# Weights of a decoder step loaded and split two chunks at a time

## The chip, the cores and the metric

The kernel runs on one core of a Trainium2 chip. The metric is the device time of one execution in microseconds (us), and the time given for a kernel is the median over its runs.

## What is computed

One inference step of a decoder of two layers, for a prompt of 256 positions and for 8 sample sequences of one position, together 264 columns of 2048 channels. In each layer:

```
z = rmsnorm(x) @ w_in                       # 2048 -> 11 * 512
A: conv31(a_v * sigmoid(a_g)) -> layernorm -> silu
B: b_b * conv3(b_c * b_x)
C: conv4 -> RG-LRU recurrence, times gelu(c_g)
D: rotary q, k; chunkwise retention with carried state; per-head norm; silu gate
x = x + concat(A, B, C, D) @ w_out          # 2048 -> 2048
h2 = rmsnorm(x)
x = x + (silu(conv3(h2 @ w_ffn_gate)) * (h2 @ w_ffn_up)) @ w_ffn_down   # 2048 -> 5632 -> 2048
```

The outputs are a final rmsnorm of x and the new states of all convolutions, the recurrence and the retention. Everything is float32.

## The kernel before

Every weight matrix is cut on the host into chunks of 128 x 1024 float32 (512 KB, eight blocks of 128 x 128). A layer has 384 chunks, both layers 768, and all engines go through them in one order. I call them c0, c1 and so on. They pass through a ring of RING = 6 slots in three stages:

- SyncE's queue loads a chunk into `raw` (L216). It waits for `lo_made`: the chunk that had the slot must have been split.
- ScalarE makes the high part `wh`, a rounded copy in the matmul's fp32r format (L227, in `hi`). It waits for the load and for `chunk_used`: TensorE must be through with the chunk six places back.
- VectorE makes the low part `wl = raw - wh` (L711, in `lo`). It waits for `hi_made`.

TensorE waits for `lo_made` once per chunk and then does three matmuls for each block (L501 to L503: high x high, high weight x low activation, low weight x high activation), so 24 per chunk, and signals `chunk_used`.

The first 11 groups of 8 chunks of a layer are the input projection, 4 are the output projection, then gate, up and down groups alternate over 11 blocks of the MLP. Groups `gate` and `up` have four tiles of two chunks each; the down part has eight chunks, and in each of them two tiles are added to x by VectorE (L1079, `down_pair`), to which TensorE comes back two chunks later.

ScalarE and VectorE do all the other arithmetic too, each in one fixed program order. On VectorE, `lows_to(n)` splits chunks up to count n; it stands after the taking of each tile out of PSUM (`take`, `gate_tile`, `up_tile`, `down_pair`) with n = the count of chunks that are done at this tile + LEAD, and ahead of the mixer steps that hang on the same tile (the table `after`). `done(p)` is the count at which tile p is complete. On ScalarE a table `plan` of small steps is worked off between the `hi` calls: a step of tile p comes after `hi` of chunk done(p) + 5. TensorE has its own table `hooks` of mixer matmuls after given tiles.

Places that the prediction speaks of: the retention states (`s_new`, L895 on VectorE, and `read_state`, L620 on TensorE, after tiles 26 and 27); the decay of the recurrence (`h_decay`, L385 and L388 on ScalarE, and `b_square`, L946 to L955 on VectorE, tiles 36 to 38); the output projection's first group (c88 to c95 of a layer, whose first tile is complete at count 93, L1035); the last down group of a layer, which waits for the low part of the hidden tiles (`h_low`, L1074) and is followed, in the first layer, by the split of x for the next layer (L231, L751) and the sums of squares (L758 to L769).

Of the kernel before, what the change touches and what calls it, by code (L numbers as in the profile page):

```python
# [47 lines left out]
LEAD = 5  # L48
# [52 lines left out]
def hybrid_step(nc, x_in, w_in_all, par_in, sa_in, wg_in, sr_in, wf_in, fs_in, gains_in, tab_in,  # L101
                y_out, par_out, sa_out, rp_out, rs_out, fs_out, fp_out):
    ctx = ExitStack()
    with ctx:
# [65 lines left out]
        raw_loaded = [sem(f"raw_loaded{i}") for i in range(RING)]  # L170
# [24 lines left out]
        @block.sync  # L195
        def _(sync):
            def load_x(n):
                sync.dma_start(x[:, 4 * n:4 * n + 4, :], x_in[:, 4 * n:4 * n + 4, :]).then_inc(x_loaded[n], 16)

            def load_first(i):  # L200
                sync.dma_start(raw[:, i, :], w_in_all[i, :, :]).then_inc(raw_loaded[i], 16)

            load_x(0)
            load_x(1)
            load_first(0)
            load_first(1)
            load_x(2)
            load_first(2)
            load_x(3)
            load_first(3)  # L210
            sync.dma_start(tab[:, :], tab_in).then_inc(tab_loaded, 16)
            load_first(4)
            load_first(5)
            for c in range(RING, ALL):
                sync.wait_ge(lo_made, c + 1 - RING)
                sync.dma_start(raw[:, c % RING, :], w_in_all[c, :, :]).then_inc(raw_loaded[c % RING], 16)  # L216
# [3 lines left out]
        def _(act):  # L220
            def hi(c):

                i = c % RING
                act.wait_ge(raw_loaded[i], (c // RING + 1) * 16)

                act.wait_ge(chunk_used.sem, c + 1)
                act.activation(wh[:, i, :], raw[:, i, :], ACT.Copy).then_inc(hi_made, 1)  # L227
# [31 lines left out]
            for kk in range(KT):  # L259
                act.wait_ge(x_loaded[kk // 4], 16)  # L260
                split_x(kk, lambda t: gains[:, 0, t:t + 1])
                if kk == 7:
                    hi(0)
# [5 lines left out]
            for l in range(DEPTH):  # L269
# [171 lines left out]
                for n in range(RING, 8 * G_LOOP):  # L441
                    hi(l * CHUNKS + n)
                    while plan and done(plan[0][0]) + LEAD <= n:
                        plan.pop(0)[1]()
# [260 lines left out]
        def _(dve):  # L705
            tt, stt = dve.tensor_tensor, dve.scalar_tensor_tensor

            def lo(i, made):

                dve.wait_ge(hi_made, made)  # L710
                tt(wl[:, i, :], raw[:, i, :], wh[:, i, :].bitcast(F32), ALU.subtract).then_inc(lo_made, 1)  # L711
# [3 lines left out]
            def lows_to(end):  # L715

                nonlocal n_lo
                while n_lo < min(end, ALL):
                    n_lo += 1
                    lo((n_lo - 1) % RING, n_lo)  # L720
# [51 lines left out]
            for kk in range(KT):  # L772
                dve.wait_ge(x_loaded[kk // 4], 16)
                split_x(-1, KT, kk, lambda t: gains[:, 0, t:t + 1])
                if kk == 7:
                    lows_to(1)
# [6 lines left out]
            for l in range(DEPTH):  # L783
# [305 lines left out]
                gate_conv(0, lambda: lows_to(n_lo + 1))  # L1089
# [4 lines left out]
                for blk in range(1, NBLK):  # L1094
# [7 lines left out]
                    gate_conv(blk * 4, lambda: lows_to(n_lo + 1))  # L1102
# [155 lines left out]
```

## Time and profile before

| | |
|---|---|
| median of 3 runs | 2437.76 us (2436.48 to 2439.02) |
| the profiled execution | 2436.67 us, its span 2434.9 us |
| TensorE matmul busy | 2342.9 us, 96% of the span |
| VectorE busy | 1663.8 us, 68% |
| ScalarE busy | 983.9 us, 40% |
| mean granted TensorE clock | 0.98 of full |
| moved by DMA | 426.06 MB, 175 GB/s over the span |

The span is what the profiler saw from the first to the last instruction; the execution's own time is 1.8 us longer. Busy shares are means over stages that differ: in the MLP TensorE is never idle, in the mixer stage of each layer it is.

### The profile page before, as it was taken

Reading aid. Unit: us, or ns where it says so; the run is one execution under the profiler, and the core shown is the slowest. Engines: PE = TensorE matmul, PEld = TensorE weight load, DVE = VectorE, ACT = ScalarE, POOL = GpSimd, SP = SyncE. Lnnn points to the kernel's source line nnn. Section 1 sums busy time; section 2 is a strip of 40 time slices with the busy share of each in tenths; the row PEclk is TensorE's granted clock in tenths of the full one; section 3 lists DMA queues with packets and bytes.
Section 4 is the critical chain, followed back from the end, with each engine's and each line's share of the span. In section 5 each row is a group of like instructions: output and inputs, shape, how many; then the busy total and the mean of one; then the engine's idle time right before and its main releaser. Section 6 shows DMA issues by size and latency. Waiting matters only on the chain.

```text
span 2434.9 us, 44179 instructions
## 1 busy us (share of the span) xinstructions
PE 2342.9 (96%) x18842; PEld 2319.8 (95%) x18842; DVE 1663.8 (68%) x2612; ACT 983.9 (40%) x1074; POOL 0.2 (0%) x4
## 2 busy tenths in 40 slices
PE   7998989999999999999999899899999999999996
PEld 7987989999999999999999889899999999999996
DVE  7895676666666666666779937766666666666665
ACT  5332544444344334443453326344334433333442
POOL 0000000000000000000000000000000000000000
PEclk9998999999999999999999979999999999999998
DMA  7544446555555555555564434555555555555551
GB/s 262 180 156 138 150 136 205 179 189 169 189 182 180 184 184 183 181 171 189 178 204 162 164 121 157 168 182 181 184 185 181 173 181 188 182 178 190 182 182 72
DMA packets 118948, 426.06 MB, mean 175 GB/s; under 512 B 15456, under 2 KB 15712, under 8 KB 118752
## 3 DMA queue, kind: packets, MB, share of 16 engines
q1 hardware_dynamic: 111312, 405.80, 50.4%
q10 hardware_dynamic: 7440, 17.44, 2.0%
q8 instruction: 149, 2.44, 0.4%
q14 instruction: 47, 0.39, 0.0%
HBM read 413.71 MB, written 9.48 MB: 174 GB/s over the span
## 4 chain that ended last, share of the span: by engine, by line
PE 86%; DVE 9%; DVEq 3%; ACT 1%; issue 1%; DMA 0%; ACTq 0%
PE bank L501 28%; PE bank L502 28%; PE bank L503 27%; DVE av L738 3%; DVE wl L711 2%; DVEq L739 1%; PE bank L620 1%; DVEq L896 1%; PE bank L613 1%; PE bank L631 0%; PE bank L648 0%; DVE q L948 0%; DVE q L951 0%; ACT xh L231 0%; DVE x L1129 0%
## 5 line engine op out<-in xcount | busy, mean ns | idle before, releaser
L227 ACT ACTIVATE wh<-raw 128x1024 fp32r<-128x1024 f32 x768 | 812.9, 1062 | 1304.2 <-PE bank L503 1282.0
L501 PE MATMUL bank<-xh,wh 128*128 128x264 f32 x4224 | 1215.5, 288 | 39.2 <-DVE wl L711 39.2
L502 PE MATMUL bank<-xl,wh 128*128 128x264 f32 x4224 | 1207.3, 286 | 0.0
L503 PE MATMUL bank<-xh,wl 128*128 128x264 f32 x4224 | 1206.1, 286 | 0.0
L711 DVE TENSOR_TENSOR wl<-raw,wh 128x1024 fp32r<-128x1024 f32 x768 | 916.9, 1220 | 34.3 <-ACT wh L227 7.9
L501 PEld LDWEIGHTS bank<-xh,wh 128*128 128x128 f32 x4224 | 806.7, 191 | 48.7 <-DVE wl L711 29.6
L502 PEld LDWEIGHTS bank<-xl,wh 128*128 128x128 f32 x4224 | 807.0, 191 | 0.4
L503 PEld LDWEIGHTS bank<-xh,wl 128*128 128x128 f32 x4224 | 802.7, 190 | 0.0
L501 PE MATMUL bank<-mh,wh 128*128 128x264 f32 x1920 | 547.2, 285 | 8.6 <-DVE ml L1074 5.3
L502 PE MATMUL bank<-ml,wh 128*128 128x264 f32 x1920 | 547.0, 285 | 0.0
L503 PE MATMUL bank<-mh,wl 128*128 128x264 f32 x1920 | 544.4, 284 | 0.0
L501 PEld LDWEIGHTS bank<-mh,wh 128*128 128x128 f32 x1920 | 362.8, 189 | 9.4 <-issue 5.6
L502 PEld LDWEIGHTS bank<-ml,wh 128*128 128x128 f32 x1920 | 362.6, 189 | 0.0
L503 PEld LDWEIGHTS bank<-mh,wl 128*128 128x128 f32 x1920 | 361.8, 188 | 0.0
L1079 DVE TENSOR_TENSOR x<-x,bank 128x264 f32<-128x264 f32 x352 | 135.1, 425 | 123.7 <-PE bank L503 123.7
L1046 DVE TENSOR_TENSOR q<-bank,rs 128x264 f32<-128x264 f32 x88 | 38.0, 432 | 243.8 <-PE bank L503 243.8
L738 DVE SCALAR_TENSOR_TENSOR av<-u,par,av 128x255 f32<-128x255 f32 (+29 forms) x240 | 96.4, 464 | 2.7
L738 DVE SCALAR_TENSOR_TENSOR k<-q,wf,k 128x255 f32<-128x255 f32 (+1 forms) x176 | 73.1, 478 | 0.0
L1069 DVE TENSOR_TENSOR v<-k,tmp 128x264 f32<-128x264 f32 x44 | 19.1, 434 | 76.1 <-ACT k L255 73.9
L1035 DVE TENSOR_TENSOR x<-x,bank 128x264 f32<-128x264 f32 x32 | 13.7, 428 | 71.7 <-PE bank L503 71.7
L1065 DVE TENSOR_TENSOR std<-bank,rs 128x264 f32<-128x264 f32 x44 | 18.9, 429 | 25.1 <-PE bank L503 25.1
L1074 DVE TENSOR_TENSOR ml<-v,mh 128x264 fp32r<-128x264 f32 x88 | 35.3, 426 | 0.0
(183 smaller groups left out, 717.0 us busy)
## 6 DMA issues: line engine op xcount, KB each, us to landing
raw<-in_weights SPq DMA_DIRECT2D x768, 512.0 KB, 4.1
x<-in_x_in SPq DMA_DIRECT2D x4, 528.0 KB, 6.2
out_y<-x ACTq DMA_DIRECT2D x4, 528.0 KB, 2.7
s_own<-in_ret_state ACTq DMA_DIRECT2D x4, 512.0 KB, 5.8
k<-in_ret_state ACTq DMA_DIRECT2D x4, 512.0 KB, 4.5
out_new_ret_sample<-s_own ACTq DMA_DIRECT2D x4, 512.0 KB, 3.3
out_new_ret_sample<-k ACTq DMA_DIRECT2D x4, 512.0 KB, 4.6
dg<-in_ffn_state ACTq DMA_DIRECT2D x2, 528.0 KB, 3.7
```

What stands on the lines that cost most here:

```text
L227: act.activation(wh[:, i, :], raw[:, i, :], ACT.Copy).then_inc(hi_made, 1)
L501: pe.matmul(out, w_hi, rh, start=first, stop=False)
L502: pe.matmul(out, w_hi, rl, start=False, stop=False)
L503: return pe.matmul(out, w_lo, rh, start=False, stop=last)
L613: i = pe.matmul(bank[:, 4 + c, :], kv8[:, 0, h, :], vd_v[:, 4 * c:4 * c + 4, :].rearrange("p b v -> p (b v)"), start=True, stop=True)
L620: i = pe.matmul(bank[:, 6, h * B + b:h * B + b + 1], states(h)[:, b, :], q[:, h, SEQ + b:SEQ + b + 1], start=True, stop=True)
L711: tt(wl[:, i, :], raw[:, i, :], wh[:, i, :].bitcast(F32), ALU.subtract).then_inc(lo_made, 1)
L738: stt(dst[:, m, n:SEQ], src[:, m, 0:SEQ - n], weight(m, j), dst[:, m, n:SEQ], ALU.mult, ALU.add)
L739: i = dve.drain()
L1046: tt(q[:, m, :], bank[:, m, 0:T], rs[:, :], ALU.mult).then_inc(bank_empty.sem, 1)
L1074: tt(hl[:, m, :], v[:, m, :], hh[:, m, :].bitcast(F32), ALU.subtract).then_inc(S["h_lo"].sem, 1)
L1079: i = tt(x[:, 2 * j + n, :], x[:, 2 * j + n, :], bank[:, 4 + 2 * (j % 2) + n, 0:T], ALU.add)
```

## The change

Loads, high parts and low parts are made for two neighbouring chunks (even, odd) in one instruction. The six slots stay, used as three pairs with one load semaphore each; the first six loads stay single. `hi` does nothing for an even chunk and both for an odd one; `lows_to` makes a pair when both of it are asked for. LEAD on VectorE goes from 5 to 6; ScalarE's table keeps its 5 as a literal. At the start the split of chunk 0 at `kk == 7` falls away, and in the MLP's `gate_conv` the three calls between the taps, which made one low part each, ask for the pair up to count 16 of the block.

```diff
-LEAD = 5
+LEAD = 6
...
-        raw_loaded = [sem(f"raw_loaded{i}") for i in range(RING)]
+        raw_loaded = [sem(f"raw_loaded{i}") for i in range(RING // 2)]
...
-            for c in range(RING, ALL):
-                sync.wait_ge(lo_made, c + 1 - RING)
-                sync.dma_start(raw[:, c % RING, :], w_in_all[c, :, :]).then_inc(raw_loaded[c % RING], 16)
+            for c in range(RING, ALL, 2):
+                i = c % RING
+                sync.wait_ge(lo_made, c + 2 - RING)
+                sync.dma_start(raw[:, i:i + 2, :], w_in_all[c:c + 2, :, :].rearrange("a p n -> p a n")).then_inc(raw_loaded[i // 2], 16)
...
             def hi(c):
 
-                i = c % RING
-                act.wait_ge(raw_loaded[i], (c // RING + 1) * 16)
+                if c % 2 == 0:
+                    return
+                i = c % RING - 1
+                act.wait_ge(raw_loaded[i // 2], (c // RING + 2) * 16)
 
                 act.wait_ge(chunk_used.sem, c + 1)
-                act.activation(wh[:, i, :], raw[:, i, :], ACT.Copy).then_inc(hi_made, 1)
+                act.activation(wh[:, i:i + 2, :], raw[:, i:i + 2, :], ACT.Copy).then_inc(hi_made, 2)
...
-                if kk == 7:
-                    hi(0)
                 if kk == 11:
                     hi(1)
...
-                    while plan and done(plan[0][0]) + LEAD <= n:
+                    while plan and done(plan[0][0]) + 5 <= n:
...
-                tt(wl[:, i, :], raw[:, i, :], wh[:, i, :].bitcast(F32), ALU.subtract).then_inc(lo_made, 1)
+                tt(wl[:, i:i + 2, :], raw[:, i:i + 2, :], wh[:, i:i + 2, :].bitcast(F32), ALU.subtract).then_inc(lo_made, 2)
...
-                while n_lo < min(end, ALL):
-                    n_lo += 1
-                    lo((n_lo - 1) % RING, n_lo)
+                while n_lo + 2 <= min(end, ALL):
+                    n_lo += 2
+                    lo((n_lo - 2) % RING, n_lo)
...
-                gate_conv(0, lambda: lows_to(n_lo + 1))
+                gate_conv(0, lambda: lows_to(c0 + G_GATE0 * 8 + 16))
...
-                    gate_conv(blk * 4, lambda: lows_to(n_lo + 1))
+                    gate_conv(blk * 4, lambda: lows_to(cb + 16))
```

How the instructions stand on the engines shows at three places. On VectorE, around tile 26 of a layer (the take of `cg`, then low parts, then the outer product's operand `u` and the new retention state), before and of the change:

```order
L728 TENSOR_TENSOR cg<-bank,rs 128x264 [waits chunk_used]
L711 TENSOR_TENSOR wl<-raw,wh 128x1024 [waits hi_made] x2
L884 TENSOR_TENSOR u<-kv,tab 8x1024 [waits outer]
L895 SCALAR_TENSOR_TENSOR s_own<-s_own,bank 128x512 [waits s_loaded0]
L895 SCALAR_TENSOR_TENSOR s_own<-s_own,bank 128x512
```

```order
L729 TENSOR_TENSOR cg<-bank,rs 128x264 [waits chunk_used]
L712 TENSOR_TENSOR wl<-raw,wh 128x2048 [waits hi_made]
L883 TENSOR_TENSOR u<-kv,tab 8x1024 [waits outer]
L894 SCALAR_TENSOR_TENSOR s_own<-s_own,bank 128x512 [waits s_loaded0]
L894 SCALAR_TENSOR_TENSOR s_own<-s_own,bank 128x512
```

The place of the low parts is the same; they were c57 and c58 of the layer and are now the pair c58, c59.

On ScalarE, around the decay of the recurrence (`k` the input gate, `ag` and `e` the decay's two functions), before and of the change:

```order
L377 ACTIVATE k<-bank,par 128x264 x3
L227 ACTIVATE wh<-raw 128x1024 [waits chunk_used,raw_loaded0]
L227 ACTIVATE wh<-raw 128x1024 [waits chunk_used,raw_loaded1]
L385 ACT_TABLE_LOAD
L385 ACTIVATE ag<-q,sp 128x264 [waits ixr]
L385 ACTIVATE ag<-q,sp 128x264 x3
L388 ACTIVATE e<-q,sp 128x264 x4
L227 ACTIVATE wh<-raw 128x1024 [waits chunk_used,raw_loaded2]
L227 ACTIVATE wh<-raw 128x1024 [waits chunk_used,raw_loaded3]
```

```order
L378 ACTIVATE k<-bank,par 128x264 x3
L230 ACTIVATE wh<-raw 128x2048 [waits chunk_used,raw_loaded0]
L386 ACT_TABLE_LOAD
L386 ACTIVATE ag<-q,sp 128x264 [waits ixr]
L386 ACTIVATE ag<-q,sp 128x264 x3
L389 ACTIVATE e<-q,sp 128x264 x4
L230 ACTIVATE wh<-raw 128x2048 [waits chunk_used,raw_loaded1]
```

Ahead of the decay stand the high parts of c78 and c79 in both; behind it those of c80 and c81, now in one instruction.

On VectorE, at the last down group of the first layer (`x` the adds of the down pairs, `ml` the low parts of the hidden tiles, `xl` those of the next layer's x), before and of the change:

```order
L711 TENSOR_TENSOR wl<-raw,wh 128x1024 [waits hi_made]
L1074 TENSOR_TENSOR ml<-v,mh 128x264 [waits h_hi] x4
L1079 TENSOR_TENSOR x<-x,bank 128x264 [waits chunk_used]
L1079 TENSOR_TENSOR x<-x,bank 128x264
L711 TENSOR_TENSOR wl<-raw,wh 128x1024 [waits hi_made]
L1079 TENSOR_TENSOR x<-x,bank 128x264 [waits chunk_used]
L1079 TENSOR_TENSOR x<-x,bank 128x264
L711 TENSOR_TENSOR wl<-raw,wh 128x1024 [waits hi_made]
L751 SCALAR_TENSOR_TENSOR xl<-x,gains,xh 128x264 [waits x_hi] x2
```

```order
L712 TENSOR_TENSOR wl<-raw,wh 128x2048 [waits hi_made]
L1073 TENSOR_TENSOR ml<-v,mh 128x264 [waits h_hi] x4
L1078 TENSOR_TENSOR x<-x,bank 128x264 [waits chunk_used]
L1078 TENSOR_TENSOR x<-x,bank 128x264
L1078 TENSOR_TENSOR x<-x,bank 128x264 [waits chunk_used]
L1078 TENSOR_TENSOR x<-x,bank 128x264
L712 TENSOR_TENSOR wl<-raw,wh 128x2048 [waits hi_made]
L752 SCALAR_TENSOR_TENSOR xl<-x,gains,xh 128x264 [waits x_hi] x2
```

The low part ahead of `ml` was c380 alone and is now c380 with c381; between the adds a low part stood after every pair, now a double one after every second.

## Rows read from the trace of the kernel before

**Rows 1.** The page: busy time by engine, and the chain that ended last.
```profile
PE 2342.9 (96%) x18842; PEld 2319.8 (95%) x18842; DVE 1663.8 (68%) x2612; ACT 983.9 (40%) x1074; POOL 0.2 (0%) x4
...
PE bank L501 28%; PE bank L502 28%; PE bank L503 27%; DVE av L738 3%; DVE wl L711 2%; DVEq L739 1%; PE bank L620 1%; DVEq L896 1%; PE bank L613 1%; PE bank L631 0%; PE bank L648 0%; DVE q L948 0%; DVE q L951 0%; ACT xh L231 0%; DVE x L1129 0%
```

**Rows 2.** Four stretches (us): length, busy of each engine, granted clock, DMA.
```profile
80.00:160.00 80.00, 73.87 (x589) 72.62 (x589) 78.05 (x139) 30.72 (x30) 0.00 (x0) 0.98 0.50 165
199.00:240.00 41.00, 30.72 (x154) 25.95 (x153) 14.28 (x20) 8.74 (x8) 0.00 (x0) 0.75 0.33 106
560.00:760.00 200.00, 200.00 (x1655) 200.00 (x1654) 130.25 (x207) 80.00 (x84) 0.00 (x0) 1.00 0.55 182
1196.00:1226.00 30.00, 30.00 (x250) 30.00 (x250) 27.37 (x51) 18.93 (x29) 0.00 (x0) 1.00 0.52 170
```

**Rows 3.** Groups by shape: busy us, mean ns; idle before and its releasers.
```profile
L227 ACT ACTIVATE wh<-raw 128x1024 fp32r<-128x1024 f32 x768 | 812.9, 1062 | 1304.2 <-PE bank L503 1282.0 <-DMA raw<-in_weights 21.8
L251 ACT ACTIVATE mh<-v 128x264 fp32r<-128x264 f32 x88 | 35.2, 407 | 0.0
L711 DVE TENSOR_TENSOR wl<-raw,wh 128x1024 fp32r<-128x1024 f32 x768 | 916.9, 1220 | 34.3 <-ACT wh L227 7.9 <-issue 0.5
L758 DVE TENSOR_TENSOR e<-x 128x1056 f32<-128x1056 f32 x12 | 15.1, 1258 | 1.1
L762 DVE TENSOR_TENSOR e<-e 128x528 f32<-128x528 f32 x20 | 14.1, 707 | 2.8 <-ACT e L462 1.6
```

**Rows 4.** TensorE's waits: us in total, times, longest.
```profile
PE bank L501 <- DVE wl L711: 42.5, 13, 12.0
PE bank L620 <- DVEq L896: 20.6, 4, 5.1
```

**Rows 5.** VectorE, then ScalarE, in order of time at tile 26: start, us.
```profile
199.90 0.43 DVE L728 TENSOR_TENSOR cg<-bank,rs 128x264 f32<-128x264 f32 x1 [2.44 <-PE bank L503]
200.25 2.35 DVE L711 TENSOR_TENSOR wl<-raw,wh 128x1024 fp32r<-128x1024 f32 x2
202.52 1.21 DVE L884 TENSOR_TENSOR u<-kv,tab 8x1024 f32<-8x1024 f32 x1
...
199.96 1.06 ACT L227 ACTIVATE wh<-raw 128x1024 fp32r<-128x1024 f32 x1 [1.84 <-PE bank L503]
```

**Rows 6.** VectorE at the last down group of layer 1.
```profile
1188.46 0.77 DVE L1079 TENSOR_TENSOR x<-x,bank 128x264 f32<-128x264 f32 x2 [0.81 <-PE bank L503]
1189.35 1.23 DVE L711 TENSOR_TENSOR wl<-raw,wh 128x1024 fp32r<-128x1024 f32 x1
1190.49 1.46 DVE L1074 TENSOR_TENSOR ml<-v,mh 128x264 fp32r<-128x264 f32 x4
```

**Rows 7.** VectorE at the decay, at c87 and at count 93; ScalarE at the decay, and when c87 is used.
```profile
307.68 1.23 DVE L711 TENSOR_TENSOR wl<-raw,wh 128x1024 fp32r<-128x1024 f32 x1 [0.88 <-ACT wh L227]
...
343.52 2.35 DVE L711 TENSOR_TENSOR wl<-raw,wh 128x1024 fp32r<-128x1024 f32 x2
...
364.05 0.43 DVE L1035 TENSOR_TENSOR x<-x,bank 128x264 f32<-128x264 f32 x1 [10.52 <-PE bank L503]
364.39 5.76 DVE L711 TENSOR_TENSOR wl<-raw,wh 128x1024 fp32r<-128x1024 f32 x5
...
304.97 1.72 ACT L388 ACTIVATE e<-q,sp 128x264 f32<-128x264 f32 x4
...
349.60 1.06 ACT L227 ACTIVATE wh<-raw 128x1024 fp32r<-128x1024 f32 x1 [1.11 <-PE bank L503]
```

**Rows 8.** The start: TensorE's first matmul, its first quick one, and VectorE behind the sums of squares.
```profile
12.01 0.56 PE L501 MATMUL bank<-xh,wh 128*128 128x264 f32 x1 [12.01 <-DVE wl L711]
...
17.21 0.32 PE L503 MATMUL bank<-xh,wl 128*128 128x264 f32 x1
...
32.11 4.62 DVE L711 TENSOR_TENSOR wl<-raw,wh 128x1024 fp32r<-128x1024 f32 x4
```

**Rows 9.** Loads of weights: KB each, median us from issue to landing.
```profile
raw<-in_weights SPq DMA_DIRECT2D x768, 512.0 KB, 4.1
```

More of the change, by code:

```diff
@@ L200, in load_first @@
             def load_first(i):
-                sync.dma_start(raw[:, i, :], w_in_all[i, :, :]).then_inc(raw_loaded[i], 16)
+                sync.dma_start(raw[:, i, :], w_in_all[i, :, :]).then_inc(raw_loaded[i // 2], 16)
             load_x(0)
@@ L774, in _ @@
                 split_x(-1, KT, kk, lambda t: gains[:, 0, t:t + 1])
-                if kk == 7:
-                    lows_to(1)
                 if kk == 11:
```

## The prediction

> **What bounds the kernel now.** The page first: TensorE is busy for 2342.9 of 2434.9 us, and 83% of the chain that ended last is its three matmul lines; VectorE's `av` taps and low parts hold another 5% [rows 1]. Stretches of time say where that small rest lies [rows 2]: from 560 to 760 us, in the MLP, TensorE is busy for all 200 us with 1655 matmuls, so a chunk of 24 takes 24 x 200/1655 = 2.90 us, and nothing that VectorE (65%) or ScalarE (40%) does matters unless TensorE starts to wait. From 80 to 160 us VectorE is busy for 78 of 80 us and TensorE only for 74; from 199 to 240 us TensorE has 30.7 of 41 us at a clock of 0.75. TensorE's waits by releaser name two things: 42.5 us in 13 waits for a low part, 12.0 of it before the first matmul, and 20.6 us in 4 waits for the retention state [rows 4]. So the change counts where a mixer step or a low part that TensorE waits for gets earlier or later, and not through busy time.
>
> **The pieces.** High part: 1062 ns for 1024 columns against 407 ns for 264, so 0.862 ns a column and 1062 + 883 = 1.94 us for 2048. Low part: (1258 - 707)/528 = 1.044 ns a column, so 1.22 + 1.07 = 2.29 us; two single ones take 2.35 us and let the next instruction start after 2.27 (202.52 - 200.25), a double one after 2.21 [rows 3, 5]. Nobody has run these widths here; bounds are 1.06 and 2.12 us for the high part, 2.1 and 2.44 us for the low part (one and two singles, less the overlap). I take the slopes.
>
> **What the pair does to a wait.** Take T as the moment when a tile is complete, at even count d. Before, `lows_to(d + 5)` wanted high parts up to chunk d + 4, the last of which ScalarE could start at count d - 1, 2.9 us before T. Now `lows_to(d + 6)` wants the pair (d+4, d+5), and `hi` may start it only at count d, at T itself. Tile 26 has T = 199.88: the take starts at 199.90, low parts at 200.25, the next step at 202.52, T + 2.64 [rows 5]. Now the high part runs from T + 0.08 (ScalarE's 199.96) to T + 2.02, the low part from T + 2.06, and the next step starts at T + 2.06 + 2.21 = T + 4.27. So wherever VectorE is on time, every pair costs it 1.6 us; where it is over 1.7 us late, nothing, and it gains 0.06 us a pair.
>
> **In the MLP this is covered.** Gate and up tiles come every 5.8 us and need 4.3 us plus a `h_low` of 0.4. Down is tightest: a pair of adds stands at each chunk, 0.9 us with the drain (1188.46 to 1189.35), with 0.81 us idle before it [rows 6], so VectorE has room. Adds at T, double low part until T + 4.3, the next adds until T + 5.2, and TensorE comes to those banks at T + 5.8: a margin of 0.6 us. In `gate_conv` the silu now comes after the high part of the block's chunk 17 and not of 18, so VectorE waits less there. Loads: a pair may be loaded from the end of the low parts six chunks earlier, at T' + 4.3, and is wanted six chunks, 17.4 us, after T': 13 us, against 4.1 us for 512 KB; even twice that, 8.2 us, is covered [rows 9]. I charge nothing for the MLP.
>
> **Start and first mixer stretch.** The first high part waits for tile kk = 11 and its own two chunks, so TensorE starts about 4 us later than 12.01. But before, c5 had its low part only at 32.11 to 33.3, behind the sums of squares; LEAD = 6 puts it ahead of them [rows 8]. The first chunk ran at half clock until 17.2 and so took 5.5 us. TensorE now does c0 to c5 without a break (16.1 + 5.5 + 5 x 2.9 = 36.1), and waits for the pair (6,7) behind the squares: these start 3.2 us later (35.3), the pair is there at 37.6. Count 7 comes at 40.9 instead of 41.5: -0.6. At tile 8 VectorE loses 1.6 us as above, then it is the late engine until 160 us and wins 12 x 0.07 = 0.9 us by the time of the scores. Layer 1: -0.6 + 1.6 - 0.9 = +0.1, layer 2 without the start +0.7. Sum **+0.8**. The stalls of TensorE for low parts in this stretch get shorter by the longer lead, but it then waits longer for keys and scores, which hang on VectorE's same chain; I count no gain.
>
> **Retention states.** Tiles 26 and 27: TensorE stops at count 54 until `s_new` is made, and again at 56; those are the 4 waits of about 5 us. VectorE is on time there (2.44 us idle), so each gets 1.6 us longer [rows 4, 5]: **+6.4**. Nothing stands between.
>
> **End of the mixer.** From tile 30 VectorE is delayed by the same 1.6 us; gate steps after tile 36 come 1.3 us later, thus the decay too. High parts of c80, c81 stand behind the decay (L388): before, VectorE needed only c80 there, idle for 0.88 us, and made its low part at 307.68 [rows 7]. Now it waits for both: 1.3 + (1.94 - 0.95) + (2.21 - 1.14) = 3.4 us later for the reciprocals and all behind. One more wait of 1.1 us comes at pair (88,89), whose high part stands behind that of the recurrence. Against it, each pair is one chunk further ahead: the pair before c88 ended at 344.7 + 1.2 (343.52 is where c87 starts), and now ends at 349.7, where TensorE, held up and partly at half clock in c87, reached c88 at 349.5 (ScalarE's next high part, free from then on, starts at 349.60) [rows 7]. Restart and clock add 0.3 to 1.9 us. I take +1.2 a layer, **+2.4**.
>
> **Count 93.** The output projection's first tile is complete at 93, and before, c93 was itself only asked for there: VectorE idle for 10.52 us, then the low part 364.39 to 365.6, while TensorE stood since 364.0 [rows 7]. `lows_to(88 + 6)` makes c93 one tile earlier: -1.6 us and -0.3 us of restart, each layer, **-3.9**.
>
> **Last down group.** `ml` stands behind the low part of c380, whose high part was done: adds at 1188.46, low part, `ml` at 1190.49 [rows 6]. The pair (380,381) starts its high part at that same count: 1188.52 + 1.94 = 1190.46, low part until 1192.7. So +2.2 us, each layer: **+4.4**.
>
> **Into layer 2.** From 1196 to 1226 VectorE is busy for 27.4 of 30 us [rows 2]. Now it waits about 1.1 us at pairs (382,383) and (384,385), whose high parts share ScalarE with x's. The adds of the fifth down pair, behind the first sum of squares, end 16.8 us after c376; TensorE wants them at 14.9. With 0.15 us at the third and two restarts of 0.3 us TensorE loses 2.7 us; VectorE's own end (before at 1226) slips by 5, under the cover of c384 to c389, 17.4 us. **+2.7**.
>
> Sum: 0.8 + 6.4 + 2.4 - 3.9 + 4.4 + 2.7 = +12.8 us on the profiled execution's 2436.67 us: 2449.5. It lies 1.1 us under the median, so I say 2450.
>
> **A rule against the trace.** Low parts are 2% of the chain, 49 us; a double one saves 0.15 of 2.44 us busy, 6%, so 3 us [rows 1, 3]. The Trainium skill ("Perfetto Trace Analysis", Optimizing Scalar/DVE Operations) says that grouping into larger operations helps if the engine is saturated, and that where these engines are not saturated but cause bubbles on others, breaking up may be better. By its first half the sum would be 2434, by its second it ends above. VectorE is saturated in the 80 us window alone; elsewhere the second half is this trace's case. No run here shows it yet.
>
> **Rivals.**
> - Stalls vanish. If the mixer steps leave room, the lead of one more chunk takes up to 1.8 us (2.9 less the 1.1 by which the pair is later) off each of the 12 waits for low parts in the middle; two are counted, ten give -18: 2431 to 2432, faster. For it: 30 us of such waits [rows 4]. Against: VectorE is busy 78 of 80 us there, and its chain orders both. It decides if TensorE does not wait longer for keys and scores. 0.08.
> - The end of the mixer gives back: both half-clocked restarts there vanish, 3 to 4 us a layer. 2441 to 2443, about the edge of no change. 0.12.
> - The clock. Lengthened idle brings further half-speed time: the 0.75 of 199 to 240 us is the model [rows 2]. Six longer waits at 1.7 us (half of a 3.4 us stretch at half speed): +10, 2460. 0.12.
> - The margin in down fails. If high and low part together take 0.6 us more than taken, TensorE waits at every second pair of adds, 4 in each of some 20 groups; 0.2 us over and 0.3 us of restart give 40 us: 2490. The two singles' bound is 0.33 us over, not enough alone. 0.06.
>
> The forecast has 0.62, its own range 2444 to 2456; slower is forecast, the clock and the margin: 0.80; same 0.12; faster 0.08, where 0.2% (5 us) is about what a measurement of this kernel can tell from no change. Range 2442 to 2460: the bounds of the widths move seven waits by -0.9 to +0.3 us, the clock adds up to 10.
>
> **What would show it.** High parts of 1.94 and low parts of 2.29 us; ScalarE as releaser of VectorE's low parts with 1.5 us some 200 times (7.9 us before); four waits for the retention state of 6.5 us; `ml` at the last down group 4.2 us after its adds begin; no stop at c93; 560 to 760 us still full. It is wrong if the waits at keys and scores do not grow while those for low parts shrink, or if TensorE has gaps in the MLP.

## The result and the profile after

The kernel after takes 2456.23 us (median of 4 runs, 2455.29 to 2456.81) against 2438.08 us (2436.48 to 2439.02) for the kernel before in the same runs: a ratio of 1.0073, 95% interval 1.006 to 1.0086. It is slower by 18.2 us, where 11.9 (2450 against 2438.1) were forecast. The profiled execution took 2456.69 us with a span of 2454.9 us, 20.0 more than before, so a ledger over the two traces has to explain 20.0 us.

The page of the kernel after: busy times and the chain, then the two groups of the split and the loads.

```profile
PE 2348.7 (96%) x18842; PEld 2324.4 (95%) x18842; DVE 1638.8 (67%) x2228; ACT 910.5 (37%) x690; POOL 0.2 (0%) x4
...
PE bank L502 27%; PE bank L503 27%; PE bank L504 26%; DVEq L740 2%; DVE av L739 2%; ACT wh L230 2%; DVE wl L712 2%; PE bank L614 1%; DVEq L895 1%; PE bank L621 1%; DVEq L853 0%; DMA raw<-in_weights 0%; PE bank L632 0%; DVE q L947 0%; DVE q L950 0%
...
L230 ACT ACTIVATE wh<-raw 128x2048 fp32r<-128x2048 f32 x384 | 735.5, 1916 | 1359.0 <-PE bank L504 1355.6
...
L712 DVE TENSOR_TENSOR wl<-raw,wh 128x2048 fp32r<-128x2048 f32 x384 | 879.0, 2290 | 404.3 <-ACT wh L230 403.9
...
raw<-in_weights SPq DMA_DIRECT2D x381, 1024.0 KB, 4.8
```

Both engines that split the weights got cheaper: ScalarE's high parts went from 812.9 to 735.5 us, VectorE's low parts from 916.9 to 879.0 [rows 3]. ScalarE's high part (L230) is now in the chain with 2%, where it was not before, and VectorE is idle for 403.9 us in front of its low parts, waiting for ScalarE, where that was 7.9. The chip does less work on those two engines and takes longer. TensorE's own busy time grew by 5.8 us (2342.9 to 2348.7) for the same 18842 matmuls; the other 14.2 us of the 20.0 are added idle time.

TensorE's waits by releaser, after (us in total, times, longest), to be read against [rows 4]:

```profile
PE bank L502 <- DVE wl L712: 34.1, 10, 16.2
PE bank L621 <- DVEq L895: 27.3, 4, 6.8
PE bank L502 <- DVE ml L1073: 9.8, 2, 4.9
PE bank L502 <- issue: 7.1, 2, 3.5
...
PE bank L640 <- ACT q L363: 0.8, 2, 0.4
```

The waits for low parts shrank from 42.5 to 34.1 us (without the first of all, which grew from 12.0 to 16.2, from 30.5 to 17.9; even with the 7.1 us that the same line has under issue it is 25.0), and those for the retention state grew by 6.7, from 20.6. The same four stretches as in [rows 2] read:

```profile
80.00:160.00 80.00, 74.07 (x585) 73.07 (x583) 78.05 (x128) 28.36 (x18) 0.00 (x0) 0.96 0.49 168
199.00:240.00 41.00, 27.35 (x145) 24.36 (x144) 12.45 (x18) 4.90 (x3) 0.00 (x0) 0.71 0.26 95
560.00:760.00 200.00, 200.00 (x1654) 200.00 (x1654) 127.50 (x173) 73.52 (x50) 0.00 (x0) 1.00 0.52 182
1196.00:1226.00 30.00, 24.71 (x177) 24.32 (x178) 17.94 (x30) 14.41 (x22) 0.00 (x0) 0.89 0.40 143
```

The MLP (560 to 760 us) is as full as it was; all of the loss lies in the other kinds of stretch. The third figure from the end is TensorE's granted clock: 0.71 at the retention states against 0.75, 0.89 from 1196 to 1226 us against 1.00. The last stretch covers somewhat other work in the two kernels, since the kernel after is 9 us late by then.

VectorE, then ScalarE, at tile 26 after (compare [rows 5]), and VectorE at the last down group of layer 1 (compare [rows 6]):

```profile
200.66 0.43 DVE L729 TENSOR_TENSOR cg<-bank,rs 128x264 f32<-128x264 f32 x1 [0.76 <-PE bank L504]
202.76 2.29 DVE L712 TENSOR_TENSOR wl<-raw,wh 128x2048 fp32r<-128x2048 f32 x1 [1.66 <-ACT wh L230]
204.97 1.21 DVE L883 TENSOR_TENSOR u<-kv,tab 8x1024 f32<-8x1024 f32 x1
...
200.75 1.91 ACT L230 ACTIVATE wh<-raw 128x2048 fp32r<-128x2048 f32 x1 [7.78 <-PE bank L504]
...
1194.50 0.77 DVE L1078 TENSOR_TENSOR x<-x,bank 128x264 f32<-128x264 f32 x2 [0.78 <-PE bank L504]
1196.59 2.29 DVE L712 TENSOR_TENSOR wl<-raw,wh 128x2048 fp32r<-128x2048 f32 x1 [1.33 <-ACT wh L230]
1198.80 1.46 DVE L1073 TENSOR_TENSOR ml<-v,mh 128x264 fp32r<-128x264 f32 x4
```

ScalarE sat idle for 7.78 us before this high part, with the data loaded, because the pair's second slot was only free when the tile was complete. VectorE takes the tile at 200.66 and starts its own next step (`u`) at 204.97, 4.31 us later; before it was 2.62 (202.52 - 199.90). At the last down group `ml` starts 4.30 us after the adds, before 2.03.

**Ledger.** The trace also shows when TensorE's progress count (`chunk_used`) rose. Here "count 54" is the time from the moment when 54 chunks of the layer are used to the moment when 55 are; in layer 2 the same places are 384 higher. The delay of the kernel after against the one before, at the same count, in us:

```
place                                  layer 1        layer 2
to the end of the first mixer stretch  +0.8 (c52)     +0.5
retention states, counts 54 and 56     +3.5           +1.9
outer products, head sums (c60, c66)   +2.2           +2.2
up to c83                              -0.2           -0.2
end of the mixer, c84 to c91           +1.6           +1.2
count 93                               -1.9           -1.9
last down group (c376; c760)           +3.2           +3.2
behind it, c377 to c390                +2.7           +0.3 (c761 to the end)
start of layer 2 (c392)                               +1.0
sum                                                   +20.1
```

### The profile page after: what moved, and what is told of

Same layout as the page of the kernel before. It is cut to its first block, busy times and chain, and to the rows that moved or that the text cites. A ratio compares the mean times of both kernels' runs of the same rounds, so it can differ in the third digit from the quotient of the medians.

```text
span 2454.9 us, 43030 instructions
## 1 busy us (share of the span) xinstructions
PE 2348.7 (96%) x18842; PEld 2324.4 (95%) x18842; DVE 1638.8 (67%) x2228; ACT 910.5 (37%) x690; POOL 0.2 (0%) x4
## 4 chain that ended last, share of the span: by engine, by line
PE 82%; DVE 8%; DVEq 5%; ACT 3%; issue 1%; DMA 0%; SPq 0%; ACTq 0%
PE bank L502 27%; PE bank L503 27%; PE bank L504 26%; DVEq L740 2%; DVE av L739 2%; ACT wh L230 2%; DVE wl L712 2%; PE bank L614 1%; DVEq L895 1%; PE bank L621 1%; DVEq L853 0%; DMA raw<-in_weights 0%; PE bank L632 0%; DVE q L947 0%; DVE q L950 0%
## 5 line engine op out<-in xcount | busy, mean ns | idle before, releaser
L502 PE MATMUL bank<-xh,wh 128*128 128x264 f32 x4224 | 1214.6, 288 | 34.8 <-DVE wl L712 34.1
L230 ACT ACTIVATE wh<-raw 128x2048 fp32r<-128x2048 f32 x384 | 735.5, 1916 | 1359.0 <-PE bank L504 1355.6
L712 DVE TENSOR_TENSOR wl<-raw,wh 128x2048 fp32r<-128x2048 f32 x384 | 879.0, 2290 | 404.3 <-ACT wh L230 403.9
L502 PEld LDWEIGHTS bank<-mh,wh 128*128 128x128 f32 x1920 | 365.2, 190 | 20.1 <-issue 17.6
L234 ACT ACTIVATE xh<-x,gains 128x264 fp32r<-128x264 f32 x64 | 30.2, 503 | 21.0 <-DVE x L1034 10.3
```

The costliest lines, as they stand in the source:

```text
L230: act.activation(wh[:, i:i + 2, :], raw[:, i:i + 2, :], ACT.Copy).then_inc(hi_made, 2)
L234: act.activation(xh[:, kk, :], x[:, kk, :], ACT.Copy, scale=gain(kk)).then_inc(S["x_hi"].sem, 1)
L502: pe.matmul(out, w_hi, rh, start=first, stop=False)
L712: tt(wl[:, i:i + 2, :], raw[:, i:i + 2, :], wh[:, i:i + 2, :].bitcast(F32), ALU.subtract).then_inc(lo_made, 2)
```

## The experiments

Each kernel ran beside the kernel before, whose medians were 2438.49 us for numbers 1 to 4, 2438.28 for 5 to 8 and 2437.99 for 9 to 12; the last four ran on another chip than the first eight. The kernel after was not run again, so "less than the kernel after" is against its 2456.23 us, where before had 2438.08.

**1. Only the loads in pairs.** On the kernel before (ScalarE waits for the pair's semaphore accordingly):

```
-            for c in range(RING, ALL):
-                sync.wait_ge(lo_made, c + 1 - RING)
-                sync.dma_start(raw[:, c % RING, :], w_in_all[c, :, :]).then_inc(raw_loaded[c % RING], 16)
+            for c in range(RING, ALL, 2):
+                i = c % RING
+                sync.wait_ge(lo_made, c + 2 - RING)
+                sync.dma_start(raw[:, i:i + 2, :], w_in_all[c:c + 2, :, :].rearrange("a p n -> p a n")).then_inc(pair_loaded[i // 2], 16)
```

> The kernel before with nothing changed but the loads: two chunks at a time, 1 MB, each sent when both slots of a pair have had their low parts made; high and low parts stay single and the lead stays 5. My theory (the loss comes from the pair's high part, which starts only when the tile is complete, and from longer half-clock stretches behind the waits) gives no change: 2438, between 2436 and 2440, and no wait for a load outside the start. The rival, that the 1 MB loads themselves carry part of the loss of 18 us (they start later and their traffic is lumpier), gives 2442 or more, with ScalarE stopped by loads in the chain.

Measured: 2439.77 us, ratio 1.0006 (0.9997 to 1.0015). At most 3.7 us are the loads', and no change lies in the interval. A 1 MB load took 4.9 us from issue to landing against 4.1 for 512 KB [rows 9]:

```profile
raw<-in_weights SPq DMA_DIRECT2D x381, 1024.0 KB, 4.9
```

Per byte the wide load is 1.7 times as quick, and nothing is won. I had also expected no wait for a load outside the start, and that was wrong: ScalarE's high parts waited for loads 42 times, most of them in the mixer stages, where the kernel before had 8 such waits and 21.8 us [rows 3]:

```profile
ACT wh L232 <- DMA raw<-in_weights: 144.8, 42, 9.8
```

A pair of slots is loaded only when both are free, so the load starts later. ScalarE had room for nearly all of it; one of these waits shows in TensorE's time (count 392, below). In the kernel after no high part waited for a load.

**2. High parts single again.** On the kernel after (and `hi(0)` stands beside `hi(1)` at `kk == 11`):

```
-                if c % 2 == 0:
-                    return
-                i = c % RING - 1
+                i = c % RING
...
-                act.activation(wh[:, i:i + 2, :], raw[:, i:i + 2, :], ACT.Copy).then_inc(hi_made, 2)
+                act.activation(wh[:, i, :], raw[:, i, :], ACT.Copy).then_inc(hi_made, 1)
```

> The kernel after with the high parts made one chunk at a time again, so that the first of a pair is made in the middle of the tile; low parts stay in pairs, loads in pairs, lead 6. My theory: VectorE's low part at a complete tile then waits for about 1.0 us of high part in place of 1.9 us, 0.9 us less at each place where TensorE waits on VectorE (four state tiles a layer, the end of the mixer, the last down group, each with what the longer half-clock stretch adds), so 2447, between 2444 and 2450. The rival that the width of the low part or the loads cost the time gives 2455 to 2457; the rival that the high part is all of it gives 2439 or less.

Measured: 2441.74 us, ratio 1.0018 (1.0009 to 1.0026): 14.5 us less than the kernel after, where I had expected 9; it lies below my range of 2444 to 2450. Tile 26 on VectorE:

```profile
199.88 0.43 DVE L728 TENSOR_TENSOR cg<-bank,rs 128x264 f32<-128x264 f32 x1 [1.63 <-PE bank L503]
201.10 2.29 DVE L711 TENSOR_TENSOR wl<-raw,wh 128x2048 fp32r<-128x2048 f32 x1 [0.78 <-ACT wh L228]
203.31 1.20 DVE L882 TENSOR_TENSOR u<-kv,tab 8x1024 f32<-8x1024 f32 x1
```

The next step starts 3.43 us after the take, 0.88 earlier than in the kernel after, as expected. The delays at c60 and c66, which the prediction had not foreseen, are gone whole: count 60 takes 8.24 us, as before (8.23), and not 9.60, and count 66 takes 4.68, as before, and not 5.35. Count 60 is not a fair measure of it, as number 12 shows below.

**3. A lead of 4 at the states.** On the kernel after:

```
-                    lows_to(c0 + done(p) + LEAD)
+                    lows_to(c0 + done(p) + (4 if 24 <= p <= 33 else LEAD))
```

> The kernel after with the low parts asked for 4 chunks ahead in place of 6 behind tiles 24 to 33 only. The high part is then long made when the tile completes, so VectorE makes the low part at once. My theory: the added 1.6 us at each of the state tiles goes, with the added half-clock time of the outer products and the wait of the head sums, 4 to 5 us in each layer: 2447, between 2444 and 2450. The rival that the loss at these tiles comes from something that the shorter lead doesn't touch (width of the low part, loads) gives 2455 to 2457; if the shorter lead leaves a tile without its low part, 2460 or more.

Measured: 2447.57 us, ratio 1.0041 (1.0027 to 1.0054), 8.7 us less than the kernel after. The wide low part is the same, but its high part was made long ago, and VectorE does not stop:

```profile
201.39 0.43 DVE L729 TENSOR_TENSOR cg<-bank,rs 128x264 f32<-128x264 f32 x1 [2.51 <-PE bank L504]
201.74 2.28 DVE L712 TENSOR_TENSOR wl<-raw,wh 128x2048 fp32r<-128x2048 f32 x1
203.94 1.21 DVE L883 TENSOR_TENSOR u<-kv,tab 8x1024 f32<-8x1024 f32 x1
```

2.55 us from the take to the next step, even less than the 2.62 of the kernel before. So at these tiles it is not the time that the wide low part takes that costs, nor the load's size, but that it has to wait for a high part made late.

**4. The states first.** On the kernel after, the low parts of tiles 26 to 29 behind the mixer's steps:

```
-                    lows_to(c0 + done(p) + LEAD)
+                    if p not in (26, 27, 28, 29):
+                        lows_to(c0 + done(p) + LEAD)
                     for f in after.get(p, ()):
                         f()
+                    if p in (26, 27, 28, 29):
+                        lows_to(c0 + done(p) + LEAD)
```

> The kernel after with the low parts behind tiles 26 to 29 made after the mixer's own steps (the new states) in place of ahead of them. My theory: the states no longer wait for the ScalarE high part (1.6 us) nor for the low part itself (2.3 us), so the added time of the state tiles goes and some of what the kernel before lost there too: up to 3.9 us for each of four waits and two layers, less what the waits for the outer products keep; 2438, between 2428 and 2446. The rival that the order on VectorE isn't what TensorE waits for there gives 2455 to 2457; if the low parts come too late behind the states, above 2457.

Measured: 2438.19 us, ratio 0.9999 (0.999 to 1.0007): 18.0 us less than the kernel after, as much as its whole loss, as expected. It is not the same time, though: number 7 shows that most of it was lost in the kernel before too. TensorE's waits for the state and for low parts:

```profile
PE bank L502 <- DVE wl L712: 34.4, 10, 16.3
PE bank L621 <- DVEq L895: 11.5, 4, 2.9
```

The four waits for the state fell from 27.3 to 11.5 us, and none for low parts was added (34.1 before the edit).

**5. Only the high parts in pairs.** On the kernel before, with lead 5, single loads and single low parts, the high part as in the kernel after, and so without the split of chunk 0 at `kk == 7`.

> The kernel before with only the high parts made two chunks at a time (each pair when its second slot is free); loads and low parts single, lead 5. By my theory as the earlier runs have sharpened it, the paired high part alone costs what going back to single high parts gave, 14.5 us, less 3.9 us of the two stops at count 93 that are in both, and so here without the lead of 6: 2452, between 2446 and 2456. The rival that the high part costs only together with the paired low part, which must wait for both halves, gives 2442 or less here.

Measured: 2448.18 us, ratio 1.0043 (1.0031 to 1.0056): 9.9 us more than the kernel before. It is in the expected range, but at its lower side, and the rival of 2442 or less is out. VectorE's first low part can run (its high part is of the pair before) and covers 1.2 of the 1.9 us; the idle time before the second is 0.46 us (at the start, the missing split of chunk 0 makes the first chunk 2.1 us later):

```profile
202.86 0.43 DVE L729 TENSOR_TENSOR cg<-bank,rs 128x264 f32<-128x264 f32 x1 [1.89 <-PE bank L504]
203.21 1.22 DVE L712 TENSOR_TENSOR wl<-raw,wh 128x1024 fp32r<-128x1024 f32 x1
204.88 1.23 DVE L712 TENSOR_TENSOR wl<-raw,wh 128x1024 fp32r<-128x1024 f32 x1 [0.46 <-ACT wh L230]
```

**6. Only the lead of 6.** On the kernel before, `LEAD = 6` for the low parts (ScalarE's plan keeps 5, and the calls between the taps ask for no more than count 16 of the block).

> The kernel before with only the lead of the low parts raised from 5 to 6 chunks. The first low part behind a tile is then of a chunk whose high part is ready, and only the second one's high part (1.06 us) starts with the tile's end, which the first one's 1.2 us cover. My theory: no added wait at the state tiles, and the two stops at count 93 go, so 2434.5, between 2432 and 2437. The rival that the lead itself makes VectorE wait for ScalarE (so that it, and not the width, carries the loss) gives 2441 or more.

Measured: 2431.12 us, ratio 0.9971 (0.996 to 0.9982): 7.2 us faster than the kernel before, 3.4 more than I expected and just below my range of 2432 to 2437. The two stops at count 93 gave their 3.9 us. By the ledger of its profiled execution (6.9 us in all), 2.2 more were won up to count 52 and 1.9 in the mixer of layer 2, and 1.1 lost again elsewhere, 0.8 of them at count 383. So the lead is the only part of this change that was seen to gain time.

**7. The states first on the kernel before.** The edit of experiment 4.

> The kernel before with the two low parts behind tiles 26 to 29 made after the new states in place of ahead of them. On the kernel after the same edit gave 18 us, of which about 8 were what the paired high part had added at these tiles. My theory: 2.3 us of low parts leave the way at each of four waits in two layers, and with them part of the half-clock time behind them: 2427, between 2422 and 2432. The rival that only the kernel after was short at these tiles, because its low part waited for the high part, gives 2436 to 2440.

Measured: 2425.52 us, ratio 0.995 (0.9937 to 0.9962), 12.8 us faster. The step behind the take starts 0.35 us after it:

```profile
200.27 0.43 DVE L728 TENSOR_TENSOR cg<-bank,rs 128x264 f32<-128x264 f32 x1 [2.44 <-PE bank L503]
200.62 1.20 DVE L884 TENSOR_TENSOR u<-kv,tab 8x1024 f32<-8x1024 f32 x1
...
204.71 2.36 DVE L711 TENSOR_TENSOR wl<-raw,wh 128x1024 fp32r<-128x1024 f32 x2
```

With this edit the two kernels take 2425.5 and 2438.2 us, still 12.7 us apart, so 5.5 of the 18.2 us came by way of the low parts ahead of the steps at these four tiles. The edit takes 18.0 us off one kernel and 12.8 off the other.

**8. Three edits combined**, on the kernel before: the states first; `lows_to(... + (6 if m == 3 else LEAD))` behind tiles 40 to 43, for count 93; and the hidden rows of the last block split one group earlier:

```
+                        if blk == NBLK - 1 and n >= 20:
+                            hh_of(l, blk, 0, n - 20)
...
-                    if n == 5:
-                        for m in range(4):
-                            hh_of(l, NBLK - 1, 0, m)
...
-                for m in range(4):
-                    h_low(NBLK - 1, 0, m)
+                        if blk == NBLK - 1 and 2 <= j < 6:
+                            h_low(blk, 0, j - 2)
```

> The kernel before with three edits: the states first at tiles 26 to 29 (expected 11 us), one more chunk of lead behind tile 43 alone (3.9 us, the stops at count 93), and the hidden rows of the last block split during the down group before the last in place of ahead of the last one (4.4 us at counts 376 and 760 each). The sum is 24 us: 2414, between 2406 and 2422. The rival that the time given back at one place is lost at the next gives 2425 or more.

Measured: 2413.17 us, ratio 0.9898 (0.9884 to 0.9911), 25.1 us faster; the sum of 24 holds. TensorE's waits have no line for `ml` any more, and the state's four are at 11.5 us; those for low parts stay (42.5 before, the first of all included):

```profile
PE bank L500 <- DVE wl L710: 38.8, 11, 11.6
PE bank L619 <- DVEq L895: 11.5, 4, 2.9
```

**9. The same with a lead of 6 everywhere.**

> The combined version (states first at tiles 26 to 29, hidden rows of the last block split early) with a lead of 6 chunks everywhere in place of behind tile 43 alone. The lead of 6 by itself gave 7.2 us on the kernel before, of which 3.9 are the stops at count 93 that the combined version has already. My theory: the other 3.3 us come on top, 2410, between 2407 and 2413. The rival that the lead's other gain lay at the states, where the combined version has taken it, gives 2413 to 2415.

Measured: 2410.23 us, ratio 0.9887 (0.9873 to 0.99). 2.9 us below number 8, where 3.3 were expected, though the two intervals overlap, so this last step is likely and not certain. It is the fastest version here, 27.8 us below the kernel before and some 46 below the one after.

**10. Lead 6 with low parts in pairs.** Number 6 with the `lo` and `lows_to` of the kernel after; high parts and loads single.

> The kernel before with lead 6 and the low parts in pairs; high parts and loads stay single. Between lead 6 alone (2431.1) and the kernel after with single high parts (2441.7) lie 10.6 us, of which loads in pairs, measured alone at lead 5, are 1.3. My theory: a pair's low part can't start before the second high part, 1.06 us behind the tile's end, where the single low part of the first chunk filled that time, so the wide low part carries most of it: 2439, between 2436 and 2441. The rival that the loads or the start carry it gives 2431 to 2434.

Measured: 2441.34 us, ratio 1.0014 (1.0005 to 1.0023): 10.2 us more than number 6, and just above my range of 2436 to 2441. VectorE's steps at tile 26, number 6 first, then number 10:

```profile
197.72 0.43 DVE L728 TENSOR_TENSOR cg<-bank,rs 128x264 f32<-128x264 f32 x1 [2.44 <-PE bank L503]
198.07 2.35 DVE L711 TENSOR_TENSOR wl<-raw,wh 128x1024 fp32r<-128x1024 f32 x2
200.34 1.21 DVE L884 TENSOR_TENSOR u<-kv,tab 8x1024 f32<-8x1024 f32 x1
```

```profile
199.06 0.43 DVE L728 TENSOR_TENSOR cg<-bank,rs 128x264 f32<-128x264 f32 x1 [1.62 <-PE bank L503]
200.27 2.29 DVE L711 TENSOR_TENSOR wl<-raw,wh 128x2048 fp32r<-128x2048 f32 x1 [0.79 <-ACT wh L227]
202.48 1.20 DVE L884 TENSOR_TENSOR u<-kv,tab 8x1024 f32<-8x1024 f32 x1
```

From the take to the next step 2.62 us against 3.42. By the ledgers of the two profiled executions the added time is spread over the start (2.1 us up to count 7), both mixers, the last down groups (1.4 us each) and the start of layer 2 (1.2 us). The single low part of the first chunk hides the second chunk's high part (1.06 us, begun at the tile's end); the wide one waits for it.

**11. Lead 6 with loads in pairs.** Number 6 with the loads of number 1.

> The kernel before with lead 6 and the loads in pairs of 1 MB; high and low parts stay single. My theory: as at lead 5, about 1 us: 2432, between 2430.5 and 2434. The rival that the loads carry the rest of the loss that isn't the high part's gives 2437 or more.

Measured: 2430.89 us, ratio 0.9972 (0.996 to 0.9983), the same as number 6 (2431.12). The loads are free of blame at this lead too, though ScalarE still waited for them 13 times, 34.8 us in all.

**12. The hidden rows early, on the kernel after.** The third edit of number 8.

> The kernel after with the hidden rows of the last block split during the down group before the last. My prediction's step there was a stop of 4.4 us before that the pair lengthens: count 376 took 10.5 us and count 760 too, 7.6 us more than the 2.9 of a count without a stop. My theory: both stops go whole, 15.2 us: 2441, between 2438.5 and 2443.5. The rival that only the 4.4 us of before can go, because the pair's share moves to the count behind, gives 2447 or more.

Measured: 2440.92 us, ratio 1.0011 (1.0002 to 1.002): 15.3 us less than the kernel after. Both stops went whole: counts 376 and 760 take 2.90 us. The mixers are the same program as in the kernel after, and yet count 60 takes 8.24 us and count 444, its fellow in layer 2, 8.22, where the kernel after has 9.60 and 9.63; count 66 keeps its 5.36. VectorE at the group before the last:

```profile
1184.70 2.29 DVE L711 TENSOR_TENSOR wl<-raw,wh 128x2048 fp32r<-128x2048 f32 x1 [1.33 <-ACT wh L230]
1186.91 0.43 DVE L1072 TENSOR_TENSOR ml<-v,mh 128x264 fp32r<-128x264 f32 x1
1187.26 0.76 DVE L1077 TENSOR_TENSOR x<-x,bank 128x264 f32<-128x264 f32 x2
```

**The whole change, part by part**, from numbers 6, 11, 10, 2 and the kernel after. The steps that add up are -7.2, +10.2, +0.4 and +14.5; the line of the loads stands beside them:

```
kernel before                      2438.3
+ lead 6                           2431.1    -7.2
+ loads in pairs                   2430.9    -0.2
+ low parts in pairs (no. 10)      2441.3   +10.2 on number 6
both, and the start (no. 2)        2441.7    +0.4 on number 10
+ high parts in pairs (after)      2456.2   +14.5
```

The first and the last line are 17.9 us apart, the loss that was measured (18.2) with another median for the kernel before. VectorE's idle time in front of its low parts, waiting for ScalarE, goes 7.9 us before, 76.4 with lead 6 alone, 192.0 with low parts in pairs on top (number 10) and 403.9 after; the first step came with a faster kernel, for VectorE's idle time costs nothing where TensorE does not wait for it. The high parts in pairs cost 9.9 us alone at lead 5 (number 5) and 14.5 on top of the rest, so their price depends on what stands beside them.

## Why the prediction was right, and where its sizes were off

The forecast of slower, 2450 in a range of 2442 to 2460, held. So did its mechanism: the pair's high part starts only when the tile is complete, and what stands behind the low part waits. Its sum was 7.3 us short of the 20.1 measured.

- **Widths.** Said 1.94 and 2.29 us; measured 1.916 and 2.290.
- **What the pair does to a wait.** Said T + 4.27 in place of T + 2.64. Measured from the take (0.02 us behind T) 4.31 and 2.62. That took two causes together, which numbers 10 and 2 part: the wide low part that must wait for both high parts (0.80), and the wide high part (0.89). The prediction had not told them apart. With single high parts, nearly half of the loss of a wait (0.80 of 1.69) stays. The wait is more frequent and a little shorter than said: 291 times and 403.9 us, 1.39 each, not 200 times 1.5.
- **The MLP is covered.** Held: 560 to 760 us is full, the rival of 2490 is out.
- **Start and first mixer stretch, +0.8.** Measured 0.77 in layer 1 and 0.47 in layer 2, 1.2 in all. Between 100 and 170 us the waits for low parts went from 4.3 to 3.9 us and those at the keys and scores from 1.8 to 2.3, the way that was said, but by little; the rival "stalls vanish" is out. At the start itself I said -0.6, and it was -0.1, which can't be told apart: executions with an unchanged start (numbers 1, 7 and 8) differ from the kernel before by up to 1.1 us at count 7. With single parts and lead 6 the same place came 3.0, 2.0 and 1.6 us earlier (numbers 6, 11 and 9), so the pair took most of what the lead gives there.
- **Retention states, +6.4.** The waits behind the four states: 27.3 us in four, 6.8 each (said 6.5). But count 54 and count 56 moved by 3.5 us in layer 1 and 1.9 in layer 2, 5.4. The kernel after takes the same time for them in both layers (33.9 us); it is the kernel before that was slower in layer 2 (32.1 us against 30.4), with waits as long, 10.3 us in each layer, but 27.3 us at half clock from count 54 to count 60 against 23.9. After, it is 30.5 us in both. So the term was too large where the clock had already taken its share.
- **What I did not foresee:** the outer products (count 60) and the head sums (count 66), +4.5 us over both layers. The prediction looked no further than tile 27. The head sums now wait for ScalarE's `q` (L363, 0.8 us in two). At count 60 TensorE runs at half clock for 6.8 us where before it did for 3.4; the granted clock is the column behind the busy times (before, then after):

```profile
249.37:252.78 3.41, 3.41 (x17) 3.41 (x17) 1.28 (x2) 0.00 (x0) 0.00 (x0) 0.50 0.67 234
252.78:256.20 3.42, 3.42 (x30) 3.42 (x30) 0.00 (x0) 1.06 (x1) 0.00 (x0) 1.00 0.00 0
```

```profile
253.08:256.49 3.41, 3.41 (x13) 2.48 (x12) 2.60 (x3) 0.79 (x2) 0.00 (x0) 0.50 0.29 40
256.49:259.91 3.42, 3.42 (x18) 3.42 (x18) 0.00 (x0) 0.00 (x0) 0.00 (x0) 0.50 0.66 271
```

  This place can't be taken by itself. Number 12, with the same mixers, has 3.4 us at half clock there and a count 60 as before, but 1.0 and 0.7 us more at counts 54 and 56 of the two layers; and number 7, with single parts, has a count 60 of 9.6 and 9.7 us. From count 54 to count 60 together the two layers take 54.2 and 55.8 us before, 59.0 and 59.1 after, and 59.0 and 58.3 in number 12. So the loss here is real, and its split between the states and the outer products goes with where a half-clock stretch falls.
- **End of the mixer, +2.4.** Measured 1.55 and 1.16, 2.7 in all.
- **Count 93, -3.9.** Measured -1.93 twice, and number 6 shows it alone.
- **Last down group, +4.4.** `ml` came 4.30 us behind the adds (said 4.2), but each stop grew by 3.2 us, 6.4 in all. The wait itself is 4.9 us, 2.3 more than before (9.8 in two, against 5.3 in two); the other 0.9 to 1.0 goes with a stretch at half clock that is 6.8 us long and before was 3.4 (before, then after):

```profile
1191.45:1194.86 3.41, 3.41 (x18) 3.41 (x18) 0.50 (x2) 0.00 (x0) 0.00 (x0) 0.50 0.48 154
1194.86:1198.27 3.41, 3.41 (x30) 3.41 (x30) 2.00 (x3) 1.87 (x3) 0.00 (x0) 1.00 0.44 172
```

```profile
1198.57:1201.98 3.41, 2.61 (x12) 2.64 (x13) 1.69 (x5) 0.00 (x0) 0.00 (x0) 0.50 0.66 191
1201.98:1205.40 3.42, 3.42 (x17) 3.42 (x17) 0.38 (x2) 0.00 (x0) 0.00 (x0) 0.50 0.33 133
```

- **Into layer 2, +2.7.** Measured +2.7 at counts 377 to 390. Another 1.0 at count 392 was not in my sum. There TensorE needs the bank of layer 2's first tile. VectorE can take that tile only behind its reciprocal (L791), for which it waits for ScalarE's square root of the norm (`std`), and that is late:

```profile
1250.00 1.80 DVE L791 RECIPROCAL rs<-std 128x264 f32<-128x264 f32 x1 [2.36 <-ACT std L239]
...
PE bank L502 <- DVE av L729: 0.7, 1, 0.7
```

  Before, the tile was taken at 1238.36 us, 1.4 us before count 392 began (1239.77); after, at 1251.88, 0.2 us behind its beginning (1251.70). Number 10 has the same step (1.2), number 1 has it (1.4) because ScalarE waited 3.6 us for a load just ahead, and number 11, where it did not, has none.

The terms of the sum, 12.8, against 20.1 measured: 4.5 from the states' followers that I left out, 2.0 from the last down group, 1.0 from count 392, 0.4 from the mixer stretches, 0.3 from the end of the mixer, 0.2 at count 93 and just behind it, 0.2 at the very end, less 1.0 at the states and 0.3 up to c83. My rival "the clock" named the mechanism that brought the larger part of the difference (it had said six longer waits at 1.7 us, +10); it showed at four places (counts 60 and 376 and their fellows in layer 2), by about 1 to 1.4 us each, so about 4.8 us, near the 5.8 us by which TensorE's busy time grew for the same matmuls. That half-clock time explains these 4.8 us is read from the windows and from counts 60 and 376 in number 2, where the stretches are 3.4 us long again and the added time shrinks; no run changed the clock alone, so this share is argued and not shown.

**The rule of the prediction.** The Trainium skill ("Perfetto Trace Analysis", Optimizing Scalar/DVE Operations) ties the gain of grouping to a saturated engine, and says that breaking up may let work end sooner where an engine isn't saturated but holds up another. Number 10 bears out the second half for this kernel: low parts in pairs, 384 instructions for 768, cost VectorE less busy time (879.0 us as in the kernel after, against 914.9 in number 6) and the kernel 10.2 us. The Trainium skill (the same page, DMA Optimizations) also names larger transfers as the first remedy where HBM is highly used and the kernel is bound by DMA. This kernel isn't bound by it, and numbers 1 and 11 show no gain.

## What to carry to other kernels

When two steps of a pipeline are merged into one of twice the width, count what the merged step must wait for, not what it saves: it starts when its last input is ready and frees its slot when its last output is done, and a ring of three pairs is shallower than one of six slots though it holds the same bytes. Look at what stands behind a producer's wait in its own queue; if that is what the bound engine waits for, put it first (here 12.8 us for moving one call at four tiles), or ask for data whose inputs are long ready. A change of several edits is worth splitting: the lead of 6 alone gained 7.2 us, and pairing low and high parts lost 25. And where the clock changes, compare whole stretches and not single counts: count 60 was 1.4 us longer in one of two kernels with the same mixers (after and number 12).

## What the runs showed of the hardware that was not expected

A short wait for VectorE costs TensorE more than its own length when a stretch at 1.2 GHz follows. In the MLP TensorE was busy without a break at full clock; in the kernel before it then stood for 2.6 us at count 376, went on, and 0.4 us later the granted clock fell to half for 3.4 us. At count 376, three versions give: wait for `ml` 2.6 us and a count of 7.33 us before, 4.0 and 8.71 in number 2, 4.9 and 10.53 in the kernel after. Less the wait and the 2.90 us of a count at full clock, 1.8, 1.8 and 2.7 us are left, behind half-clock stretches of 3.4, 3.4 and 6.8 us: the first 1.4 us of added wait cost 1.4, the next 0.9 cost 1.8. So in these three the price of a wait goes in steps. A 1 MB load landed in 4.8 us, where the prediction had allowed twice the 4.1 us of a 512 KB load.
